# One hybrid diffusion step with a mixture of experts: the second expert rows of every token added on the way in, by accumulating transfers

### What does this kernel compute?

```python
def _moe(h, P, l):
    ...
    e_prob, e_idx = lax.top_k(jax.nn.softmax(el_sel, axis=-1), MOE_TOP_K)   # two experts per token
    ...
    for g in range(MOE_GROUPS):
        a = jnp.einsum('td,edf->tef', x, P['w_e_gate'][l, g])
        b = jnp.einsum('td,edf->tef', x, P['w_e_up'][l, g])
        hid = jax.nn.silu(a) * b * combine[:, g, :, None]
        y = y + jnp.einsum('tef,efd->td', hid, P['w_e_down'][l, g])

# in _layer, then in reference
x = x + g2[:, None] * _moe(h2, P, l)
y_sample = _rmsnorm(xs, norm_final)
```

### What does the change do?

`fin_d` has one row of 1024 values per token and no longer two. SyncE loads only the first rows; GpSimd waits for them in two groups (tiles 0 and 1; tiles 2, 3 and 4), and then adds each tile's second rows onto them by a transfer from HBM with `accum_op=ALU.add`, one for each tile. The sum row is added by VectorE for tiles 0 and 1 (`BY_VECTOR = 2`) and by TensorE, with the identity and behind the kept rows, for tiles 2 to 4. The kept rows open the PSUM group, and so wait for no load. ScalarE takes one square root of a constant after the last block. The overflow path is changed alike.

```diff
-        fin_d = [x.rearrange("p (s d) -> p s d", s=2) for x in
-                 [RR[:, 2 * D * i:2 * D * (i + 1)] for i in range(4)] + [RD[:, 0:2 * D]]]
+        fin_d = [RR[:, D * i:D * (i + 1)] for i in range(NT)]
+        FIRST_GROUP = [0, 0, 1, 1, 1]
...
-            def load_pairs(t):
-                for i in range(2):
-                    sp.dma_start(fin_d[t][:, i, :], out_d[i * T + t * P:i * T + (t + 1) * P, :]).then_inc(fin_in[t], 16)
+            def load_first(t):
+                sp.dma_start(fin_d[t], out_d[t * P:(t + 1) * P, :]).then_inc(first_rows_in[FIRST_GROUP[t]], 16)
...
             pool.sem_inc(scatters_done, 1)
+            def add_second_rows(t):
+                pool.dma_start(fin_d[t], out_d[T + t * P:T + (t + 1) * P, :], accum_op=ALU.add).then_inc(fin_added[t], 16)
+            for t in range(NT):
+                pool.wait_ge(first_rows_in[FIRST_GROUP[t]], 16 * FIRST_GROUP.count(FIRST_GROUP[t]))
+                add_second_rows(t)
...
+            own.link(act.activation(rms[:, 0:1], c_("eps"), ACT.Sqrt))
             for t in range(NT):
                 act.wait_ge(fin_sq, t + 1)
...
-            def add_second(t):
-                dve.wait_ge(fin_in[t], 32)
-                tt(x1[:, t, :], x1[:, t, :], fin_d[t][:, 1, :], ALU.add).then_inc(fin_sum, 1)
-            add_second(0)
+            def add_pairs(t):
+                dve.wait_ge(fin_added[t], 16)
+                tt(x1[:, t, :], x1[:, t, :], fin_d[t], ALU.add).then_inc(fin_sum, 1)
+            add_pairs(0)
             for n in range(NT + 1):
-                if n + 1 < NT:
-                    add_second(n + 1)
+                if n + 1 < BY_VECTOR:
+                    add_pairs(n + 1)
                 if n < NT:
-                    dve.wait_ge(fin_sum, n + 1)
+                    if n < BY_VECTOR:
+                        dve.wait_ge(fin_sum, n + 1)
                     dve.wait_ge(tail_full, n + 1)
                     tt(x1[:, n, :], pair_ps[n % 4][:, :], x1[:, n, :], ALU.add).then_inc(fin_sq, 1)
...
-            def first_rows(t):
-                pe.wait_ge(*freed[t])
-                pe.wait_ge(fin_in[t], 32)
-                for h in range(2):
-                    mm(halves[t][h], ident, fin_d[t][:, 0, HD2 * h:HD2 * (h + 1)], start=True, stop=False)
-            pe.wait_ge(hot_ready, KEPT)
-            first_rows(0)
-            first_rows(1)
-            pe.wait_ge(dn_free, NBLK)
-            for t in range(NT):
-                if t >= 2:
-                    first_rows(t)
+            def kept_rows(t):
                 for i in range(KEPT):
                     for h in range(2):
                         rows = slice(CAP * h, CAP * (h + 1))
-                        ins = mm(halves[t][h], hot[i][t][rows], yg[(NBLK - KEPT + i) % BUFS][rows, :], start=False,
-                                 stop=(i == KEPT - 1))
+                        ins = mm(halves[t][h], hot[i][t][rows], yg[(NBLK - KEPT + i) % BUFS][rows, :], start=(i == 0),
+                                 stop=(t < BY_VECTOR and i == KEPT - 1))
+                return ins
+            def pair_rows(t):
+                pe.wait_ge(fin_added[t], 16)
+                for h in range(2):
+                    ins = mm(halves[t][h], ident, fin_d[t][:, HD2 * h:HD2 * (h + 1)], start=False, stop=True)
+                return ins
+            pe.wait_ge(hot_ready, KEPT)
+            pe.wait_ge(dn_free, NBLK)
+            for t in range(NT):
+                pe.wait_ge(*freed[t])
+                ins = kept_rows(t)
+                if t >= BY_VECTOR:
+                    ins = pair_rows(t)
                 ins.then_inc(tail_full, 1)
```

More of the change, by code:

```diff
@@ L87 @@
 KEPT = 2
+BY_VECTOR = 2
 LAST_SENT = NBLK - KEPT - 1
@@ L725, in build @@
         MX, MG, MH, MD = ([pair_ps[n][:, HD2 * i:HD2 * (i + 1)] for i in range(2)] for n in range(4))
-        fin_d = [x.rearrange("p (s d) -> p s d", s=2) for x in
-                 [RR[:, 2 * D * i:2 * D * (i + 1)] for i in range(4)] + [RD[:, 0:2 * D]]]
+        fin_d = [RR[:, D * i:D * (i + 1)] for i in range(NT)]
         pairs_cleared = sem("pair_rows_cleared")
         tail_full, hot_ready = sem("tail_sums_full"), sem("one_hots_ready")
-        fin_in = [sem(f"pair_rows_in{t}") for t in range(NT)]
+        FIRST_GROUP = [0, 0, 1, 1, 1]
+        first_rows_in = [sem(f"first_rows_in{g}") for g in range(2)]
+        fin_added = [sem(f"second_rows_added{t}") for t in range(NT)]
         fin_sum, fin_sq, fin_rms, fin_done = (sem(f"final_{n}") for n in ("sum", "x2", "rms", "done"))
@@ L855, in _ @@
             for t in range(NT):
-                load_pairs(t)
+                load_first(t)
             n = n_further(sp)
@@ L866, in _ @@
                 for t in range(NT):
-                    sp.wait_ge(fin_in[t], 32)
-                    load_pairs(t)
+                    sp.wait_ge(fin_added[t], 16)
+                    load_first(t)
             for t in range(NT):
@@ L1074, in _ @@
                 for t in range(NT):
-                    pool.wait_ge(fin_in[t], 32)
+                    pool.wait_ge(fin_added[t], 16)
                 for kept in range(NBLK - KEPT, NBLK):
@@ L1102, in _ @@
                 pool.sem_inc(scatters_done, 1)
+                for t in range(NT):
+                    pool.wait_ge(first_rows_in[FIRST_GROUP[t]], 2 * 16 * FIRST_GROUP.count(FIRST_GROUP[t]))
+                    add_second_rows(t)
         @block.scalar
@@ L2107, in _ @@
                 for t in range(NT):
-                    dve.wait_ge(fin_in[t], 32 + 32)
-            def add_second(t):
-                dve.wait_ge(fin_in[t], 32)
-                tt(x1[:, t, :], x1[:, t, :], fin_d[t][:, 1, :], ALU.add).then_inc(fin_sum, 1)
-            add_second(0)
+                    dve.wait_ge(fin_added[t], 16 + 16)
+            def add_pairs(t):
+                dve.wait_ge(fin_added[t], 16)
+                tt(x1[:, t, :], x1[:, t, :], fin_d[t], ALU.add).then_inc(fin_sum, 1)
+            add_pairs(0)
             for n in range(NT + 1):
-                if n + 1 < NT:
-                    add_second(n + 1)
+                if n + 1 < BY_VECTOR:
+                    add_pairs(n + 1)
                 if n < NT:
-                    dve.wait_ge(fin_sum, n + 1)
+                    if n < BY_VECTOR:
+                        dve.wait_ge(fin_sum, n + 1)
                     dve.wait_ge(tail_full, n + 1)
@@ L2626, in _ @@
                 for t in range(NT):
-                    pe.wait_ge(fin_in[t], 32 + 32)
+                    pe.wait_ge(fin_added[t], 16 + 16)
             freed = [(xT_free, NBLK), (gu_free, NBLK), (ht_free, NBLK), (dn_free, NBLK), (fin_sq, 1)]
             halves = [[pair_ps[t % 4][:, HD2 * h:HD2 * (h + 1)] for h in range(2)] for t in range(NT)]
-            def first_rows(t):
-                pe.wait_ge(*freed[t])
-                pe.wait_ge(fin_in[t], 32)
-                for h in range(2):
-                    mm(halves[t][h], ident, fin_d[t][:, 0, HD2 * h:HD2 * (h + 1)], start=True, stop=False)
-            pe.wait_ge(hot_ready, KEPT)
-            first_rows(0)
-            first_rows(1)
-            pe.wait_ge(dn_free, NBLK)
-            for t in range(NT):
-                if t >= 2:
-                    first_rows(t)
+            def kept_rows(t):
                 for i in range(KEPT):
```

### Where does the old version spend its time?

How to read it: one execution, slowest core, us unless ns; L and a number is a source line. 1 busy time by engine, 2 the same in 40 slices (tenths; PEclk the granted TensorE clock), 3 DMA queues, 4 the chain that set the end, 5 groups by cost and what they waited for, 6 DMA issues and landing times.

```text
span 1060.8 us, 13977 instructions
## 1 busy us (share of the span) xinstructions
PE 997.9 (94%) x5099; PEld 604.1 (57%) x5099; DVE 568.6 (54%) x1318; ACT 229.2 (22%) x453; POOL 206.7 (19%) x270
## 2 busy tenths in 40 slices
PE   4999999999999999999999999999989999986976
PEld 2567776877655555666666666554556555443532
DVE  4577758144687678777768434245564333212237
ACT  4120001000354454444421100021121111100103
POOL 2340000010593001011121421112121333321200
PEclk9999999999999999999999999999999999988999
DMA  9952211250543343232222741571899999999994
GB/s 321 291 157 65 80 40 40 74 159 6 179 138 118 113 138 115 80 120 80 80 80 79 254 152 40 197 160 40 312 380 388 415 414 415 413 415 414 414 406 172
DMA packets 94053, 210.89 MB, mean 199 GB/s; under 512 B 7791, under 2 KB 63661, under 8 KB 85665
## 3 DMA queue, kind: packets, MB, share of 16 engines
q1 hardware_dynamic: 81952, 184.96, 48.2%
q0 software_dynamic: 11792, 24.93, 6.9%
q10 hardware_dynamic: 240, 0.11, 0.0%
HBM read 201.16 MB, written 20.40 MB: 209 GB/s over the span
## 4 chain that ended last, share of the span: by engine, by line
PE 70%; SPq 10%; DVE 10%; DMA 6%; issue 3%; ACT 2%; DVEq 0%; ACTq 0%; POOLq 0%
PE pair L2145 24%; PE pair L2138 10%; PE pair L2190 7%; SPq L789 4%; SPq L803 4%; PE pair L2521 4%; PE pair L2326 3%; PE pair L2137 3%; PE pair L2141 3%; PE pair L2410 3%; DVE hyena_region L1718 2%; DVE ring_region L1718 2%; DMA mixer_region<-in_w_e_down 2%; PE pair L2538 2%; PE pair L2359 1%
## 5 line engine op out<-in xcount | busy, mean ns | idle before, releaser
L2138 PE MATMUL pair<-hT_region,ring_region 128*128 128x512 f32 x192 | 98.3, 594 | 0.0
L1016 POOL TENSOR_TENSOR dft_region<-dft_region,padded_region 128x640 f32<-128x640 f32 x24 | 38.4, 1600 | 299.6 <-DVE padded_region L1640 299.6
L2145 PE MATMUL pair<-hT_region,ring_region 128*128 128x320 f32 x336 | 94.8, 435 | 0.1
L2145 PEld LDWEIGHTS pair<-hT_region,ring_region 128*128 128x128 f32 x336 | 63.0, 190 | 29.2 <-issue 3.9
L2019 DVE TENSOR_TENSOR mixer_region<-pair,mixer_region 128x128 f32<-128x128 f32 x32 | 9.3, 291 | 124.6 <-ACT mixer_region L1302 122.6
L2190 PE MATMUL pair<-ring_region,dft_region 128*128 128x512 f32 x160 | 73.1, 607 | 2.4 <-issue 2.3
L2137 PEld LDWEIGHTS pair<-hT_region,ring_region 128*128 128x128 f32 x192 | 35.4, 190 | 46.2 <-issue 42.7
L1718 DVE SCALAR_TENSOR_TENSOR ring_region<-ring_region,scT 128x256 f32<-128x256 f32 x112 | 56.1, 501 | 0.0
L1718 DVE SCALAR_TENSOR_TENSOR hyena_region<-ring_region,scT,hyena_region 128x256 f32<-128x256 f32 x112 | 56.0, 500 | 0.0
L1032 POOL DMA_INDIRECT mixer_region<-h_rows,token_rows x32 | 32.8, 1024 | 117.4 <-PE pair L2141 87.2
L1302 ACT ACTIVATE mixer_region<-pair 128x128 f32<-128x128 f32 x32 | 8.9, 277 | 193.9 <-PE pair L2521 135.3
(11 more groups left out here) (501 smaller groups left out, 1939.4 us busy)
## 6 DMA issues: line engine op xcount, KB each, us to landing
ring_region<-in_w_ada SPq DMA_DIRECT2D x24, 1024.0 KB, 8.1
ring_region<-in_w_gate SPq DMA_DIRECT2D x16, 1024.0 KB, 5.6
ring_region<-in_w_in SPq DMA_DIRECT2D x13, 1024.0 KB, 5.6
ring_region<-in_w_e_gate SPq DMA_DIRECT2D x11, 1024.0 KB, 18.5
ring_region<-in_w_e_up SPq DMA_DIRECT2D x11, 1024.0 KB, 22.6
ring_region<-in_w_e_down SPq DMA_DIRECT2D x20, 512.0 KB, 21.4
hyena_region<-in_w_e_gate SPq DMA_DIRECT2D x10, 1024.0 KB
hyena_region<-in_w_e_up SPq DMA_DIRECT2D x10, 1024.0 KB
```

The lines of the kernel that those rows point to most:

```text
L1016: pool.tensor_tensor(merged[:, dj, :], merged[:, dj, :], gtmp, ALU.add).then_inc(merged_add, 1)
L2138: return mm(ps_[0:m, W0 + TC:1024], lhsT, rhs[:, TC:T], start=start, stop=stop)
L2145: ins = mm(out, weights[:, kt, :], columns[:, kt, :], start=(kt == 0), stop=(kt == KD // 2 - 1))
```

### How fast was the old version?

| | |
|---|---|
| median of 3 executions | 1063.73 us (1061.49 to 1068.31) |
| the profiled execution | 1062.43 us, span 1060.8 us |
| TensorE matmul busy | 997.9 us, 94% of the span |
| VectorE busy | 568.6 us, 54% |
| ScalarE busy | 229.2 us, 22% |
| GpSimd busy | 206.7 us, 19% |
| transfers, mean of the span | 199 GB/s |
| chain that ended last, by engine | TensorE 70%, SyncE's queue 10%, VectorE 10%, transfers 6% |

### Faster or slower?

The kernel needs nearly the same time, 0.40% more.

The changed kernel takes 1069.39 us (median of 13 executions) beside 1065.61 us of the kernel before on the same chips: ratio 1.0040, 95% interval 1.0028 to 1.0051. It is slower by 3.0 to 5.4 us; forecast was a gain of about 3.5.

A forecast was written before the change was run, and what follows sets the result against it. TensorE's products, then 7.4 us of final sum, norm and store, were to set the end. Nearly 4 us off, less tile 2's lateness of 0 to 2 us, net about 3.5 of 1063.7: predicted 1060.5 us, range 1056 to 1067.

The forecast's parts named there:

- What bounds the kernel there: Last 40 us: TensorE sets the end, without a gap from 1036.30 to 1053.41, then 7.4 us of sum, norm, store.
- The two terms of gain: TensorE's tail: kept rows start about 2.1 us earlier, tile 1 needs no identity product (1.95 us); nearly 4 us together.
- The landing of the sum rows: Load, then accumulate: first rows in by 1032 to 1034, accumulations overlapped at 6.58 us, tile 2 0 to 2 us late.
- The way to a slower end: Five accumulations one behind another, some 6.6 us each: last lands near 1067, span near 1079 us; slower by over 1% 0.11.
- The rivals: Experiments' theories beside the halved rate, no chances given: GpSimd's queue slow whatever it carries; second step starts too late.

### Why was the prediction wrong?

**The main cause.** The five accumulating transfers move 194 GB/s with the transfer engines fully busy, where plain transfers move 400 to 403. They start only when first rows have landed: the first of them 12.4 us behind the first load, tile 2's 15.8 us behind it. Tile 2's sum row needs 8.84 us more and lands 24.6 us behind the first load; TensorE stands idle for 6.7 us, and its granted clock falls, which costs 2.05 us more. With the addition alone taken out of these transfers, all else kept, the kernel took 1061.99 us, 0.32% less than the kernel before; with it, 0.40% more. The addition is worth 0.72%, some 7.7 us; wait (6.7 against 1.7 us) and clock (2.05 us) make 7.0 of them in the traces.

**What bounds the kernel there: right for the kernel before, and no longer for the changed one.** The forecast took the last 17 us of TensorE's products, and the 7.4 us behind them, as what sets the end. The latter measured 7.3 us after the change, too, but ahead of them transfers set the end until tile 2's sum row had landed.

**The two terms of gain: right.** Kept rows that wait for no load, and no identity products for two tiles, were to make the products 15.4 us long, and nearly 4 us to come off. With the second rows left out altogether they ran 15.0 us without a gap, and the kernel was 0.37% (0.21 to 0.52) faster than before, 2.2 to 5.5 us.

**The landing of the sum rows: the step that failed.** The forecast had the first rows in by 1034 us at the latest, added the 6.58 us that a GpSimd scatter needed in the crowded stretch, the five accumulations overlapped, and had tile 2 at most 2 us late. It came 6.7 us late. With the two traces laid over each other at the first load behind the scatters, its sum row landed at 1046.3 us of the trace before, 5.8 us behind the forecast's latest, 1034 + 6.58 = 1040.6. Both terms were too small:

- The accumulation of tile 2 took 8.84 us, 2.3 more than the forecast's 6.58, and those of tiles 3 and 4 up to 14.1. The forecast had no row of such a transfer. What was missing was the rate: the five were in flight together, and 5 x 0.524 MB at 194 GB/s are 13.5 us of fully used engines, against 6.5 us at 403.
- The first rows were in 3.2 us later, at 1037.2 in the time of the trace before. That half the bytes would land sooner was an estimate; tile 4's rows took 13.67 us from issue to landing, though the engines were partly idle by then (busy share 0.71 at 8.1 to 10.1 us behind the first load, 0.17 at 12.4 to 14.1). Why they were late is open. The remaining 0.3 us lie between landing and issue.

Written plainly, the second rows followed first rows that were as late (13.67 us again), but landed in 3.9 to 5.7 us, less than the forecast's 6.58. TensorE waited 1.7 us, and the gain of 2.7 us between medians, 3.4 by the ratio, is near the forecast's 3.5. There the two errors nearly cancel, which is luck. How the accumulations would have done behind first rows that land by 1034 was not tried.

That accumulating halves the rate has a like in the Trainium skill: "Collectives: The Full Stack", in the section on the bandwidth ceiling, puts the reduce of a ring collective among cores at half the rate of its copy because the add needs two source reads, and gives a measured ratio of 1.93. The transfers here, from HBM into a core's own memory, come close, 400 to 194, a ratio of 2.06; that a second read is the reason, no run here shows.

**The way to a slower end** was named, but as transfers that go one behind another; they were in flight together, and it was the engines' rate. At the forecast's 6.6 us each it would have come to 1079 us; the kernel took 1069.39.

**What was left out: the clock.** No term stood for what TensorE loses behind an idle stretch. Filling the wait with products of no use brought the time from 1.0040 to 1.0019 of the kernel before, about 2 us, and left it slower.

**The rivals.** GpSimd's queue is not slow: its plain transfers ran at 400 GB/s. The Trainium skill ("DMA: Bandwidth & Descriptors", "Issuing engines are not separate DMA queues") has the transfers of all engines run on the same 16 transfer engines, and this agrees. The serial wait for the first rows is not the cause by itself either: with it kept and the addition dropped, the kernel took 1061.99 us beside 1061.58 without any second step. But it has a share in the loss while the transfers add. With the accumulations started some 11.5 us sooner, onto other bytes, the gap was gone and the kernel took 1065.69 us, 3.7 us less than the changed kernel and not clearly different from the kernel before; the rest of the gain was lost again, since a load of expert weights was delayed and TensorE waited 3.4 us for it. Releasing each tile by itself rather than in groups was not tried; tile 0's first rows lay ready some 5 us before its accumulation could start.

### What carries over to other kernels?

An addition moved into a transfer is not free: reckon it by rate, here about half of what the engines gave plain transfers, and by how full the engines are at that moment, not by the latency of one transfer. Reckon the step ahead of it by its last landing, too: one late load holds every transfer that waits for its group. Behind a load, ahead of the engine that sets the end, the accumulation cost more than the matmuls and VectorE additions that it replaced; whether it pays where the engines have idle time and nobody waits for the rows was not tried. When an experiment removes such a wait, look at whose transfer is delayed instead.

### What did the runs show of the hardware beyond that?

- An accumulating transfer also holds GpSimd longer at its issue: 0.84 to 1.53 us each, beside 0.54 to 0.59 us for the plain ones.
- Transfers did not land in the order of their issue: the five first-row loads of the changed kernel, of 512 KB each and issued within 2.3 us, took 6.9, 11.3, 7.6, 9.7 and 13.7 us. Tile 0's rows lay ready some 5 us before its group's second load let the accumulations start.
